# Reordering the start of a three-layer transformer kernel, its gate chain, the wait of an output projection and its last norm

### What is the reference?

```python
# first layer
h = rmsnorm(x, norm_mix[0])
qa, ka, va, fa, qb, kb, vb = _split(h @ w_in, SPLIT_AB)
log_f = jax.nn.log_sigmoid((fa + b_forget).astype(jnp.float32))
cum = jnp.transpose(jnp.cumsum(log_f, axis=1), (0, 2, 1))
s = q @ k * scale + cq[..., :, None] - cum[..., None, :]
...
# third layer: mixer's output projection of the merged branches, gated MLP, last norm
return rms_norm(x, final_norm_g_2)   # x * rsqrt(mean(x*x) + EPS) * g
```

### Which lines change?

- At the start ScalarE makes all eight high parts of the input, then splits slab 1, and only then squares; VectorE likewise makes all low parts before it sums squares. The first `rsqrt` comes after the first slab's products are done.
- TensorE runs eleven 32-bit matmuls on a tile of zeros first, then the first slab, then the forget gates' products, in two matmuls per tile instead of three (the high weights with their low parts 32 columns on). The norm's sum stands after five tiles of the next slab.
- The forget gates' chain is a softplus of the negated value: ScalarE makes Relu(-z) and Ln(1+Exp(-|z|)), and one scan of VectorE adds both. The sums' parts are written once (`fox`), and the head is chosen by the other operand (`fox_of`), which is made ahead.
- The lambda scalars are made later and lie in `probs`.
- The third layer's output projection waits for the low parts of the merged tiles one at a time.
- At the end the eighth square isn't added on VectorE but goes into a second matmul; ScalarE multiplies x by the last norm's weights into `g_b` beforehand, and makes Ln from the bank with scale and epsilon as its operands; VectorE then multiplies in five operations of two, two, two, one and one tiles, and two queues store them.

```diff
@@ -255,6 +255,15 @@
...
+
+FINAL = [(0, 2), (2, 4), (4, 6), (6, 7), (7, 8)]
+
+
+def y_rows(y_out, n):
+    low, high = FINAL[n]
+    return y_out[low * P:high * P, :].rearrange("(j p) s -> p j s", p=P)
@@ -396,7 +408,7 @@
...
             sp.dma_start(raw[:, 1, :], slabs[1]).then_inc(raw_landed[1], 16)
-            sp.dma_start(VT[:, 0:256], lam_in.partition_broadcast(P)).then_inc(pos_landed, 16)
+            sp.dma_start(probs[:, 0, 1, 0:256], lam_in.partition_broadcast(P)).then_inc(pos_landed, 16)
             sp.dma_start(probs[0:8, 0, 0, 0:N_REL], rel_in).then_inc(rel_landed, 16)
@@ -408,6 +420,10 @@
...
                 sp.dma_start(raw[:, 0, :], slabs[n_slabs - 1]).then_inc(raw_landed[0], 16)
+            for n in range(0, len(FINAL), 2):
+                sp.wait_ge(y_ready, n + 1)
+                sp.dma_start(y_rows(y_out, n), x[:, slice(*FINAL[n]), :]).then_inc(y_stored, 16)
+            sp.wait_ge(y_stored, 16 * len(FINAL))
@@ -472,14 +488,12 @@
...
-            pe.wait_ge(forget_split, 2)
+            pe.wait_ge(zeros_ready, 1)
+            for n in range(11):
+                pe.matmul(SC[:, 0, :], turned[:, 0, 0:P], turned[:, 0, :], start=True, stop=True)
+
...
                 pe.wait_ge(act_lo, c.lo.at(kt + 1))
-                for n, (w, h) in enumerate(((wf_hi, h_hi), (wf_hi, h_lo), (wf_lo, h_hi))):
-                    last = pe.matmul(OB[0:8, 0, :], w[:, kt, :], h[:, kt, :], start=(kt == 0 and n == 0),
-                                     stop=(kt == KT - 1 and n == 2), skip_group_check=True)
-                if kt == KT - 1:
-                    last.then_inc(forget_full, 1)
                 if kt % 4 == 0:
@@ -487,9 +501,14 @@
...
+
+            pe.wait_ge(forget_split, 3)
+            for kt in range(KT):
+                pe.matmul(OB[0:40, 0, :], wf[:, kt, :], h_hi[:, kt, :], start=kt == 0, stop=False, skip_group_check=True)
+                last = pe.matmul(OB[0:8, 0, :], wf[:, kt, 0:8], h_lo[:, kt, :], start=False, stop=kt == KT - 1,
+                                 skip_group_check=True)
+            last.then_inc(forget_full, 1)
             pe.wait_ge(small_landed, 16)
-            norm_sum(KT)
-            pe.wait_ge(masks_ready, 3)
@@ -529,11 +548,12 @@
...
                 if s == 0:
-                    pe.wait_ge(fox_ready, 4)
+                    pe.wait_ge(fox_hi, 2)
+                    pe.wait_ge(fox_ready, 6)
                 if p < 4:
...
                         rows = slice(HEAD * head, HEAD * (head + 1))
-                        pe.matmul(SC[:, 2 * b + head, 0:w], ones_r[rows, :], fox_b[rows, p, 0:w],
+                        pe.matmul(SC[:, 2 * b + head, 0:w], fox_of[rows, p, :], fox[rows, 0:w],
                                   start=True, stop=False, skip_group_check=True)
@@ -598,7 +618,10 @@
...
-            products(KT, AB_AHEAD)
+            products(KT, KT + TURN_AT)
+            norm_sum(KT)
+            products(KT + TURN_AT, AB_AHEAD)
+            pe.wait_ge(masks_ready, 3)
             for s in range(AB_STEPS + 1):
@@ -957,9 +980,9 @@
...
                 c.slab.now += 1
-            pe.wait_ge(act_lo, c.lo.at(8))
-            c.lo.now += 8
-            project_out(m_hi, m_lo)
+            gemm_slab(m_hi, m_lo, fresh=1)
+            for n in range(1, KT):
+                gemm_slab(m_hi, m_lo)
@@ -974,7 +997,11 @@
...
             swiglu(FF2_TILES - 16)
-            norm_sum(KT)
+
+            pe.wait_ge(acc_ready, c.acc.at(KT - 1))
+            pe.matmul(OB[:, 1, :], ones, acc[:, :], start=True, stop=False)
+            pe.wait_ge(sq_ready, c.acc.at(KT))
+            pe.matmul(OB[:, 1, :], ones, sq[:, (c.acc.now + KT - 1) % 2, :], start=False, stop=True).then_inc(norm_full, 1)
@@ -1071,15 +1098,9 @@
...
                 gained(j, gains_of("mix0"))
+            split(1)
+            for j in range(KT):
                 square(x[:, j, :])
-                if j == 5:
-                    split(1)
-
-            act.wait_ge(lam_in_ready, 1)
-            act.activation(small[:, 2:4], small[:, 0:2], ACT.Exp).then_inc(lam_exp, 1)
-
-
-            rsqrt(rstd)
@@ -1127,12 +1148,20 @@
...
             products(0, KT)
+            rsqrt(rstd)
+
...
             act.wait_ge(forget_in, 1)
+            act.wait_ge(neg_b_ready, 1)
+            act.activation(tmp[0:8, 3, :], tmp[0:8, 2, :], ACT.Relu, bias=small[0:8, 4:5], scale=-1.0)
             link(act.activation(tmp[0:8, 1, :], tmp[0:8, 2, :], ACT.Abs, bias=params[0:8, PC["b_forget"]]))
...
             act.activation(tmp[0:8, 1, :], tmp[0:8, 1, :], ACT.Ln, bias=ones[0:8, 0:1]).then_inc(gates_soft, 1)
+            act.wait_ge(fox_ready, 5)
+            act.activation(fox[64:72, :], tmp[0:8, 2, :], ACT.Copy).then_inc(fox_hi, 1)
             products(KT, AB_AHEAD)
+            act.wait_ge(lam_in_ready, 1)
+            act.activation(small[:, 2:4], small[:, 0:2], ACT.Exp).then_inc(lam_exp, 1)
             act.wait_ge(rel_ready, 3)
@@ -1416,6 +1445,8 @@
...
                     c.hi.now += 1
+                if finish:
+                    act.preload_act_table_set("natural_log_exp_and_others")
                 for j in range(KT):
@@ -1423,19 +1454,24 @@
...
                         square(x[:, j, :])
+                        act.activation(g_b[:, j, :], x[:, j, :], ACT.Copy,
+                                       scale=gains_of("final2")[:, j:j + 1]).then_inc(gained_out, 1)
...
             swiglu(FF2_TILES - 16, finish=True)
-            act.preload_act_table_set("natural_log_exp_and_others")
-            rsqrt(rstd)
-            for j in range(KT):
-                act.wait_ge(h32_ready, c.h32.at(1))
-                c.h32.now += 1
-                act.dma_start(y_out[j * P:(j + 1) * P, :], x[:, j, :]).then_inc(y_stored, 16)
-            act.wait_ge(y_stored, 16 * KT)
+            act.wait_ge(eps_ready, 1)
+            act.wait_ge(norm_full, c.norm.at(1))
+            link(act.activation(rstd[:, :], OB[:, 1, :], ACT.Ln, bias=small[:, 5:6], scale=1.0 / D))
+            act.activation(rstd[:, :], rstd[:, :], ACT.Exp, scale=-0.5).then_inc(rstd_ready, 1)
+            for n in range(len(FINAL)):
+                if n % 2:
+                    act.wait_ge(y_ready, n + 1)
+                    act.dma_start(y_rows(y_out, n), x[:, slice(*FINAL[n]), :]).then_inc(y_stored, 16)
+            act.wait_ge(y_stored, 16 * len(FINAL))
@@ -1524,14 +1560,14 @@
...
-            def add_out(gains=None, beside=lambda j: None, more=False, squares=True):
+            def add_out(gains=None, beside=lambda j: None, more=False, squares=True, last_apart=False):
                 for j in range(KT):
...
                         gained(j, gains)
-                    if squares:
+                    if squares and (j < KT - 1 or not last_apart):
                         add_square(j == 0)
@@ -1565,31 +1601,32 @@
...
-            factors = turned[:, 0, :]
-            link(dve.memset(factors, 0.0))
+            dve.memset(turned[:, 0, :], 0.0).then_inc(zeros_ready, 1)
+            link(dve.memset(small[:, :], 0.0))
+            dve.memset(small[:, 5:6], EPS).then_inc(eps_ready, 1)
             dve.wait_ge(params_landed, 16)
+            dve.tensor_scalar(small[0:8, 4:5], params[0:8, PC["b_forget"]], -1.0, None, ALU.mult).then_inc(neg_b_ready, 1)
             forget = params[:, PC["w_forget"]].rearrange("p (t c) -> p t c", t=KT)
-            dve.tensor_scalar(wf_hi[:, :, :], forget, 1.0, None, ALU.mult).then_inc(forget_split, 1)
+            dve.tensor_scalar(wf[:, :, 0:8], forget, 1.0, None, ALU.mult).then_inc(forget_split, 1)
             dve.wait_ge(forget_split, 1)
-            dve.tensor_tensor(wf_lo[:, :, :], forget, wf_hi[:, :, :].bitcast(F32), ALU.subtract).then_inc(forget_split, 1)
+            dve.tensor_tensor(wf[:, :, 32:40], forget, wf[:, :, 0:8].bitcast(F32), ALU.subtract).then_inc(forget_split, 1)
+            dve.tensor_scalar(wf[:, :, 8:32], params[:, 0:192].rearrange("p (t c) -> p t c", t=KT), 0.0, None,
+                              ALU.mult).then_inc(forget_split, 1)
             for j in range(KT):
                 gained(j, gains_of("mix0"))
+            for j in range(KT):
                 add_square(j == 0)
...
-            lam = VT[:, 0:256].rearrange("p (a b d) -> p a b d", a=2, b=2)
-            dve.wait_ge(pos_landed, 48)
-            prods = VT[:, 256:384].rearrange("p (a d) -> p a d", a=2)
-            link(dve.tensor_tensor(prods, lam[:, :, 0, :], lam[:, :, 1, :], ALU.mult))
-            dve.tensor_reduce(small[:, 0:2], prods, X, ALU.add).then_inc(lam_in_ready, 1)
-            dve.wait_ge(lam_exp, 1)
-            link(dve.scalar_tensor_tensor(neg_lam[:, :], small[:, 3:4], -LAM_INIT, small[:, 2:3], ALU.add,
-                                          ALU.subtract))
-
-
+            oh = CO["onehot"].start
+            for p in range(4):
+                dve.tensor_scalar(fox_of[:, p, :], ones, consts[:, oh + p:oh + p + 1], None,
+                                  ALU.mult).then_inc(fox_ready, 1)
```

(55 more changed lines are left out.)

### Where does the old version spend its time?

One profiled execution on the slowest core, in us unless ns is written; L12 is line 12 of the kernel. 1 busy time (PEld: TensorE's weight loads), 2 busy tenths in 40 slices (PEclk: granted clock), 3 DMA queues, 4 the chain that ended last, 5 costly groups with the idle time before them and its releaser, 6 DMA issues. The chain is left out here.

```text
span 2157.2 us, 28711 instructions
## 1 busy us (share of the span) xinstructions
PE 2043.6 (95%) x9992; PEld 1618.5 (75%) x9992; DVE 1000.3 (46%) x1603; ACT 906.5 (42%) x1769; POOL 870.9 (40%) x648
## 2 busy tenths in 40 slices
PE   7999999999999978899999998989999999999997
PEld 5777688888887755688888886666667878888885
DVE  6455545322355686542322265766564543323134
ACT  4555443332344654442323355655554333223233
POOL 3232355444454211254444453442113544445454
PEclk9999999999999999999999999999999999999998
DMA  4222122332222100122222221221102222222323
GB/s 143 69 69 86 58 94 96 98 98 97 97 92 84 59 30 30 39 93 95 96 98 97 97 98 59 98 88 39 40 30 69 98 78 98 98 97 95 97 93 106
DMA packets 50614, 177.88 MB, mean 82 GB/s; under 512 B 5569, under 2 KB 5833, under 8 KB 50513
## 3 DMA queue, kind: packets, MB, share of 16 engines
q1 hardware_dynamic: 47536, 171.02, 24.0%
q10 hardware_dynamic: 2976, 5.48, 0.8%
HBM read 174.36 MB, written 2.12 MB: 82 GB/s over the span
## 5 line engine op out<-in xcount | busy, mean ns | idle before, releaser
L422 POOL TENSOR_TENSOR w_lo<-raw,w_hi 128x512 fp32r<-128x512 f32 x644 | 870.7, 1373 | 1267.2 <-ACT w_hi L993 1267.1
L993 ACT ACTIVATE w_hi<-raw 128x512 fp32r<-128x512 f32 x644 | 371.0, 624 | 846.4 <-PE gemm_banks L449 825.8
L447 PE MATMUL gemm_banks<-h_hi,w_hi 128*128 128x512 f32 x1512 | 614.3, 406 | 9.5 <-POOL w_lo L422 2.9
L449 PE MATMUL gemm_banks<-h_hi,w_lo 128*128 128x512 f32 x1512 | 593.2, 392 | 0.0
L448 PE MATMUL gemm_banks<-h_lo,w_hi 128*128 128x512 f32 x1512 | 592.6, 392 | 0.0
L447 PEld LDWEIGHTS gemm_banks<-h_hi,w_hi 128*128 128x128 f32 x1512 | 284.8, 188 | 94.2 <-issue 24.4
L447 PE MATMUL gemm_banks<-u_hi,w_hi 128*128 128x512 f32 x848 | 330.4, 390 | 4.2 <-POOL w_lo L422 2.9
L449 PEld LDWEIGHTS gemm_banks<-h_hi,w_lo 128*128 128x128 f32 x1512 | 284.6, 188 | 62.5
L449 PE MATMUL gemm_banks<-u_hi,w_lo 128*128 128x512 f32 x848 | 329.9, 389 | 0.0
L448 PE MATMUL gemm_banks<-u_lo,w_hi 128*128 128x512 f32 x848 | 329.9, 389 | 0.0
L448 PEld LDWEIGHTS gemm_banks<-h_lo,w_hi 128*128 128x128 f32 x1512 | 285.3, 189 | 56.7 <-issue 2.4
(11 more groups left out here) (302 smaller groups left out, 1952.7 us busy)
## 6 DMA issues: line engine op xcount, KB each, us to landing
raw<-slabs SPq DMA_DIRECT2D x322, 512.0 KB, 3.2
table<-rel_rows ACTq DMA_DIRECT2D x4, 512.0 KB, 4.0
y_t<-x ACTq DMA_DIRECT2D x8, 256.0 KB, 2.1
x<-x_t SPq DMA_DIRECT2D x4, 256.0 KB, 6.8
x<-x_t ACTq DMA_DIRECT2D x4, 256.0 KB, 7.2
cos<-pos SPq DMA_DIRECT2D x2, 256.0 KB, 10.1
consts<-consts_packed SPq DMA_DIRECT2D x1, 452.5 KB, 8.4
params<-params_packed ACTq DMA_DIRECT2D x1, 211.5 KB, 4.4
```

What stands on the lines that cost most here:

```text
L422: pool.tensor_tensor(w_lo[:, j, part], raw[:, j, part], w_hi[:, j, part].bitcast(F32), ALU.subtract).then_inc(slab_split, 1)
L447: pe.matmul(out, high, rhs_hi, start=first, stop=False)
L449: return pe.matmul(out, low, rhs_hi, start=False, stop=last)
L993: act.activation(w_hi[:, m % 2, part], raw[:, m % 2, part], ACT.Copy).then_inc(slab_hi, 1)
```

### How fast was the old version?

| | |
|---|---|
| measured times, three runs | 2154.93, 2156.08, 2157.78 us (median 2156.08) |
| profiled execution, its own time | 2158.98 us |
| its span in the profile | 2157.2 us |
| TensorE matmuls busy | 2043.6 us (95%) |
| VectorE, ScalarE, GpSimd busy | 1000.3, 906.5, 870.9 us (46, 42, 40%) |
| mean granted TensorE clock | 0.983 |
| a large product's matmul, mean | 390 to 406 ns, overlapping the next |

### Did it help?

New time over old: 0.9971, so close to no change.

The changed kernel took 2153.0 us (median; 2147.35 to 2154.83) against 2158.32 us (2154.93 to 2161.19) for the kernel before, run beside it. The ratio is 0.9971, 95% interval [0.9961, 0.9981]: faster by 6.2 us (4.1 to 8.4), where 11 us had been forecast. The forecast of 2145 us started from a median of 2156.08 us for the kernel before; this series measured 2.2 us more for it.

What follows compares the result with a forecast made beforehand. TensorE was taken to bound the kernel, so only its waits and slow-clock stretches could be won: -7 (projection) -1.5 (start) -2.5 (end) = -11 us, or 2145.0 us, range 2140.5 to 2149.5.

Steps and rivals of the forecast that it cites:

- three stretches: Whole kernel: only the output projection, the start of the first layer and the end change, -7 -1.5 -2.5 = -11 us.
- Projection, forecast -7 us: Output projection: waiting tile by tile removes TensorE's 4.7 us wait and the slow stretch of twelve matmuls, -7 us.
- Start, forecast -1.5 us: Start of the first layer: the 4.9 us wait and about 1.5 us at low clock shrink, net only -1.5 us.
- main step: Start: the norm sum comes about 3.5 us later, so transposes needing scaled V get a new wait of about 3 us.
- the gate chain's hold on a weight split: Start: ScalarE's longer gate chain also holds up a weight split; no separate size given.
- The warm-up matmuls: Start: eleven full-precision matmuls, each about 0.85 us, end near 12.5 us, so the first product starts later.
- End, forecast -2.5 us: End: shorter norm, -0.7 -0.7 us, and wide closing multiplies, about 1 us of 6.26 us; total -2.5 us.
- the landing of the stores would stay as it was: End: the store's landing time was taken as unchanged within the -2.5 us.

### Why was the prediction wrong?

What carried the gain was the output projection: with its tile-by-tile wait alone the kernel went from 2157.06 to 2151.52 us, ratio 0.9973 [0.9963, 0.9983], -5.8 us, where the whole change gave 6.2 us beside its own series of before. The forecast was 11 us, and the step that failed is that only three stretches of the kernel would change: attention, whose code is the same, took some 5 us longer in the traces. Of the 8.0 us between the forecast 2145 us and the measured 2153.0, 2.2 come from the kernel before, which stood at 2156.08 us in the forecast and measured 2158.32 here; the rest is the gain that failed to come. Point by point:

- **Projection, forecast -7 us: right.** Before, TensorE waited 4.7 us for the last of eight merged tiles though it needed that one only 21 matmuls later, and then ran twelve matmuls at about 0.42 us instead of 0.23. Waiting per tile took both away: the stretch around it took 34.2 to 35.4 us in three traces with the old wait and 27.9 us in all five with the new one. The Trainium skill, "TensorE: Matmul & The Clock Gate", Part 1, puts matmuls of 512 columns 426.7 ns apart at the lower clock of 1.2 GHz; the traces agree, at 0.43 us.
- **Start, forecast -1.5 us: near in size and right in its main step.** The prediction had the 4.9 us wait at the first scores replaced by one of about 3 us behind a later norm, and so it was. The norm's sum was put behind five tiles of the next slab, V could be scaled only at 29.26 us instead of 24.68, and TensorE waited 2.9 us at its transposes and then ran at low clock, a granted 0.83 between 30 and 40 us where before it was 0.83 between 40 and 50. From the span's start to the same large matmul (the 60th high-by-high one) it took 74.5 to 76.1 us in three traces with the new start, and 76.1 to 78.2 us in four with the old one: 2.0 us less on average, though only 0.4 us in the first pair of traces. In the whole time it isn't to be seen: with the new start alone the kernel took 2157.39 us against 2157.06, +0.2 us (-1.9 to +2.2). With the rest of the change kept, but the sum put back ahead of the second slab, and VectorE's scaling of it ahead of other copies, the 2.9 us wait and the slow matmuls vanished, the same matmul came at 72.1 us, 3.4 us sooner than on average with the late norm, and the kernel took 2144.46 us against 2157.06, ratio 0.9945 [0.9932, 0.9959]. So the late norm used up most of what the start can give up to there (3.4 of 5.4 us). Of the other costs that the prediction counted, the gate chain's hold on a weight split cost TensorE nothing in the changed kernel and 1.1 us of waiting with the early norm. The warm-up matmuls ended at 13.6 us and not near 12.5, as the first three of eleven ran at low clock (the records of these matmuls, two for each, began 0.85 us apart there and 0.43 after), and the first product began at 13.08 us where before it began at 10.14; they spared the 7 to 12 matmuls at low clock that followed there. No run leaves them out, so what they cost or give by themselves is not shown.
- **End, forecast -2.5 us: it gave 1.7 us.** The norm and the multiplies got shorter as foreseen; what failed here is the step that the landing of the stores would stay as it was. VectorE finished its last multiply 3.1 us sooner, counted from TensorE's last large matmul (9.2 us after it instead of 12.3), but the kernel now ends 3.9 us after that multiply instead of 2.5: the DMA engines, busy by six to nine tenths while it stored before, are now nearly full throughout. Stores of 512 KB took 3.1 us to land and the last ones of 256 KB 3.5 and 3.9 us, where eight of 256 KB on one queue had taken 2.1. The profile of the DMA after, over 2140 to 2153 us in 40 slices (busy tenths, and GB/s):

```profile
DMA  0000000000000000000089999999999999999200
GB/s 0 0 0 0 0 0 0 0 0 0 0 0 0 0 0 0 0 0 0 0 309 365 397 365 372 384 353 397 378 391 365 397 378 372 391 378 391 70 0 0
...
y_t<-x ACTq DMA_DIRECT2D x1, 256.0 KB, 3.9
y_t<-x SPq DMA_DIRECT2D x1, 256.0 KB, 3.5
```

 The same of before, over 2144 to 2158 us:

```profile
DMA  0000000000000000069797988979797988910000
GB/s 0 0 0 0 0 0 0 0 0 0 0 0 0 0 0 0 0 240 380 263 380 275 392 316 339 363 281 386 258 398 269 380 316 339 380 35 0 0 0 0
...
y_t<-x ACTq DMA_DIRECT2D x8, 256.0 KB, 2.1
```

 The 2.10 MB of output at about 380 GB/s need some 5.5 us, more than the 4.70 us in which VectorE makes them. Whether larger stores or the second queue had a part in the longer landing was not tested. The Trainium skill, "DMA: Bandwidth & Descriptors", Specifications, gives about 358 GB/s for one core's share of the memory and 435 GB/s for the fabric; here the rate was 365 to 397 GB/s in 15 of the 18 slices with stores, above the first figure and below the second.
- **"Only three stretches change": the step that failed, and the largest miss.** The traced parts that the change touches sum to what was forecast (2.0 + 7.4 + 1.7 = 11.1 us), and the timed gain is 6.2. In the traces the rest was given back in attention code of which no line was changed: in two traces of each kernel the three parts gave 10.2 us on average, attention took 4.8 us more, and the spans fell by 5.5. Attention took, in the second and third layer together, 604.9 and 601.7 us in two traces of before and 610.3 and 605.9 us in two of the changed kernel. What differs is the clock. In the third layer's part TensorE was idle for 38.2 us in the first trace of before and 38.4 in that of the changed kernel, but busy for 339.3 and 345.7, with 26 and 46 of the same 840 large matmuls at low clock. There TensorE pauses often, and its clock falls after a pause or holds. In the trace of before a pause of 1.66 us (waiting for ScalarE's `probs`) near 1587 us was followed by matmuls at full clock:

```profile
1587.07 0.87 PE L895 MATMUL score_banks<-consts,probs 128*128 128x128 f32 x6 [1.66 <-ACT probs L1110]
1588.02 1.08 PE L855 MATMUL gemm_banks<-kcmp,QT 128*128 128x64 f32 x8
...
1589.22 0.39 PE L448 MATMUL gemm_banks<-h_lo,w_hi 128*128 128x512 f32 x1
1589.45 0.39 PE L449 MATMUL gemm_banks<-h_hi,w_lo 128*128 128x512 f32 x1
```

 The same pause in the first trace of the changed kernel, 1.67 us long, was followed by the low clock:

```profile
1588.98 0.87 PE L918 MATMUL score_banks<-consts,probs 128*128 128x128 f32 x6 [1.67 <-ACT probs L1131]
1589.93 1.64 PE L878 MATMUL gemm_banks<-kcmp,QT 128*128 128x64 f32 x8
...
1591.90 0.63 PE L464 MATMUL gemm_banks<-h_lo,w_hi 128*128 128x512 f32 x1
1592.33 0.63 PE L465 MATMUL gemm_banks<-h_hi,w_lo 128*128 128x512 f32 x1
```

 The three local gains stand, but they don't add up to the total. I had taken a stretch with unchanged code for a stretch of unchanged length.

What stays open is whether the changed start lengthens attention on average or whether these traces drew it so. For chance speaks that the changed kernel's third-layer attention took 384.1 us in one execution and 379.8 in another, and that the kernel with the new start and the early norm took 379.3. For a share of the change speaks the whole set of traces: both layers' attention took 601.7 to 606.0 us in four traces with the old start (604.3 on average) and 605.9 to 610.3 in three with the new one and the late norm (607.9). The timed runs don't part the two. The new start alone, 2.0 us shorter in its own stretch, timed at +0.2 us; but the kernels with the old start fall short as well, with the projection alone at -5.8 us for 7.4 in its stretch, and with projection and end at -7.3 us (-9.7 to -5.0) for 9.1. The prediction named uncertainties in the three stretches and none in the other 2,000 us.

### What carries over to other kernels?

Wait for an operand where it is used and not where its loop begins: one wait for eight tiles cost 4.7 us and another 2.7 us of low clock behind it. When a reduction is moved later to fill the engine ahead of it, count forward to what needs its result; here the norm's sum moved back by 4.6 us, and the transposes that need it stood right behind it, so TensorE waited 2.9 us. And when the end of a kernel is shortened, compare the rate at which results are made with the rate at which they are stored.

In forecasting a small gain, add the spread of the stretches that are not touched. Two executions of the same program differed by 4.3 us in a stretch of 380 us in which TensorE pauses again and again, for up to 4.5 us. A stretch of 604 us with three pauses over 1 us, the longest 1.5, kept its length to 0.15 us in all eight traces.

### What did the runs show of the hardware that had not been expected?

- The same pause doesn't always bring the low clock: after 1.66 us matmuls went on at 0.39 us in one trace, after 1.67 us at 0.63 us in the other.
- The number of matmuls at low clock at the start differs between executions of the same instructions: 7, 12 and, with the same start in another kernel, 11. The Trainium skill, "TensorE: Matmul & The Clock Gate", Part 1, says of the start of one kernel that the count of slow matmuls differs from run to run (6, 11 or 14); these traces agree.
- Stores alone kept the DMA engines nine tenths busy at 353 to 397 GB/s for over 5 us. With them issued faster, in larger pieces and on two queues, one of 256 KB took 3.5 or 3.9 us to land instead of 2.1.
